# Gated layers: a head's side work in ten places between k-steps instead of thirteen

**Profile.** The page is one execution under the profiler, slowest core; times in us unless marked ns, Lnnn a source line. Parts: engine busy times, 40 slices in busy tenths (PEclk is TensorE's granted clock), DMA queues, the critical chain, the costliest instruction groups (busy, mean ns, idle before and its releaser), DMA issues.

```text
span 2710.0 us, 50454 instructions
## 1 busy us (share of the span) xinstructions
PE 2679.9 (99%) x21037; PEld 2597.0 (96%) x21037; DVE 1264.9 (47%) x1717; ACT 958.9 (35%) x1440; POOL 166.1 (6%) x182
## 2 busy tenths in 40 slices
PE   8999999999999999999999999999999999999998
PEld 7999999999888899999998899999999999999998
DVE  5555443444554554334456554433445555442442
ACT  5444321222454432222345633222234544221233
POOL 2101000001000010000112210000011101000001
PEclk9999999999999999999999999999999999999999
DMA  3222223233333222323322232232322222232232
GB/s 110 69 65 78 86 88 91 85 91 88 114 95 106 73 84 87 93 78 93 88 69 81 66 82 74 88 94 78 91 81 83 67 65 86 86 94 84 85 97 76
DMA packets 440461, 229.71 MB, mean 85 GB/s; under 512 B 15780, under 2 KB 436864, under 8 KB 440336
## 3 DMA queue, kind: packets, MB, share of 16 engines
q1 hardware_dynamic: 438688, 226.89, 28.8%
q10 hardware_dynamic: 1200, 0.59, 0.1%
q0 software_dynamic: 448, 0.45, 0.1%
HBM read 219.03 MB, written 8.87 MB: 84 GB/s over the span
## 4 chain that ended last, share of the span: by engine, by line
PE 96%; DVE 2%; ACT 1%; issue 1%; DMA 0%; SPq 0%; DVEq 0%; ACTq 0%
PE slot L1772 85%; PE aux L1740 2%; PE aux L1917 1%; PE aux L2143 1%; PE aux L2139 1%; PE aux L1999 1%; PE aux L1936 1%; PE aux L2053 1%; PE aux L1932 1%; DVE w_lo L1118 1%; DVE xg_lo L1130 0%; PE slot L2196 0%; PE slot L1780 0%; PE aux L1882 0%; PE aux L1807 0%
## 5 line engine op out<-in xcount | busy, mean ns | idle before, releaser
L1772 PE MATMUL slot<-xg_hi,w_hi 128*128 128x272 f32 x4352 | 919.9, 293 | 3.8 <-DVE gla_sq L1136 2.2
L1772 PE MATMUL slot<-xg_hi,w_lo 128*128 128x272 f32 x4352 | 900.1, 288 | 0.0
L1772 PE MATMUL slot<-xg_lo,w_hi 128*128 128x272 f32 x4352 | 897.7, 288 | 0.0
L1772 PEld LDWEIGHTS slot<-xg_hi,w_hi 128*128 128x128 f32 x4352 | 683.0, 188 | 24.5 <-issue 18.5
L1772 PEld LDWEIGHTS slot<-xg_lo,w_hi 128*128 128x128 f32 x4352 | 684.0, 189 | 0.0
L1772 PEld LDWEIGHTS slot<-xg_hi,w_lo 128*128 128x128 f32 x4352 | 680.0, 189 | 0.0
L1118 DVE TENSOR_TENSOR w_lo<-raw,w_hi 128x1024 fp32r<-128x1024 f32 (+3 forms) x368 | 479.4, 1303 | 238.8 <-ACT w_hi L591 230.5
L591 ACT ACTIVATE w_hi<-raw 128x1024 fp32r<-128x1024 f32 (+4 forms) x369 | 409.3, 1109 | 359.3 <-PE slot L1772 345.7
L1772 PE MATMUL slot<-h_hi,w_hi 128*128 128x272 f32 x1386 | 286.2, 288 | 0.0
L1772 PE MATMUL slot<-h_hi,w_lo 128*128 128x272 f32 x1386 | 285.9, 287 | 0.0
L1772 PE MATMUL slot<-h_lo,w_hi 128*128 128x272 f32 x1386 | 285.9, 287 | 0.0
(11 more groups left out here) (303 smaller groups left out, 2385.1 us busy)
## 6 DMA issues: line engine op xcount, KB each, us to landing
raw<-in_l_ffn_w_in_dram SPq DMA_DIRECT2D x176, 512.0 KB, 3.7
raw<-in_l_ffn_w_out_dram SPq DMA_DIRECT2D x64, 704.0 KB, 4.5
raw<-in_l_gla_w_in_dram SPq DMA_DIRECT2D x48, 512.0 KB, 3.7
raw<-in_l_att_w_qkv_dram SPq DMA_DIRECT2D x24, 512.0 KB, 3.7
raw<-in_l_lru_w_in_dram SPq DMA_DIRECT2D x24, 512.0 KB, 3.7
raw<-in_l_gla_w_out_dram SPq DMA_DIRECT2D x16, 512.0 KB, 3.6
raw<-in_l_lru_w_out_dram SPq DMA_DIRECT2D x7, 768.0 KB, 4.8
att_bias<-bias_scratch SPq DMA_DIRECT2D x8, 512.0 KB, 4.0
```

What stands on the lines that cost most here:

```text
L1772: ins = pe.matmul(slot[par][:, hf, 0:HALF], w[par][:, k, :], a[:, k0 + k, hf * HALF:(hf + 1) * HALF], start=(k == 0 and at == 0), stop=(k ...
```

**Timings so far.**

| what | value |
|---|---|
| time, median of 3 runs | 2711.2 us (2710.2 to 2712.86) |
| profiled execution: time, span | 2711.69 us, 2710.0 us |
| TensorE busy (matmul) | 2679.9 us, 99% of the span |
| VectorE, ScalarE, GpSimd busy | 1264.9, 958.9, 166.1 us |
| chain that ended last | PE 96%, DVE 2%, ACT 1%, issue 1% |
| mean granted TensorE clock | 0.997 of full speed |

**Task.**

```python
def gla_chunk(S, xs):
    qc, kc, vc, gc = xs
    b = jnp.cumsum(gc, axis=2)
    q_e = qc * jnp.exp(b)
    k_e = kc * jnp.exp(-b)
    a = jnp.where(causal, jnp.einsum('bhtd,bhsd->bhts', q_e, k_e), 0.0)
    o = jnp.einsum('bhts,bhsv->bhtv', a, vc) + jnp.einsum('bhtd,bhdv->bhtv', q_e, S)
    b_last = b[:, :, -1:, :]
    S_new = jnp.exp(b_last[:, :, 0, :])[..., None] * S + jnp.einsum(
        'bhsd,bhsv->bhdv', kc * jnp.exp(b_last - b), vc)
    return S_new, o

def gla_mixer(h, S0, w_in, w_gate_a, w_gate_b, b_gate, head_norm, w_out):
    q, k, v, r = jnp.split(h @ w_in, [hk, 2 * hk, 2 * hk + hv], axis=-1)
    g = jax.nn.log_sigmoid(((h @ w_gate_a) @ w_gate_b + b_gate)) / GLA_GATE_TAU
    ...
    S, o = lax.scan(gla_chunk, ...)
    o = o * lax.rsqrt(jnp.mean(o * o, axis=-1, keepdims=True) + EPS) * head_norm
    return (o * jax.nn.silu(r)) @ w_out, S
```

**Change tried.** TensorE's program turns both halves of a head's values after k-step 39, together with the sample's scores (before: the scores and the first half after 37, the second half after 39). The eight parts of a head's output come four after k-step 56 and four after 60 (before: two each after 55, 57, 59 and 61). ScalarE's program reads the two turned halves at n = 40 and n = 41 (before: 38 and 40).

```diff
@@ ScalarE, head_step
-                    if n in (38, 40):
-                        v_rows(h, (38, 40).index(n))
+                    if n in (40, 41):
+                        v_rows(h, (40, 41).index(n))
@@ TensorE, head_step
-                    if n == 37:
+                    if n == 39:
                         scores_sample(h)
                         turn_v(h, 0)
-                    if n == 39:
                         turn_v(h, 1)
@@ TensorE, head_step
-                    if n in (55, 57, 59, 61):
-                        m = 2 * (55, 57, 59, 61).index(n)
-                        for at in (m, m + 1):
-                            out(h, at // QT, at % QT)
+                    if n in (56, 60):
+                        for t in range(QT):
+                            out(h, (56, 60).index(n), t)
```

**After the run.** The kernel needs nearly the same time, 0.14% more.

The changed kernel took 2716.36 us (median of 20 runs, 2714.62 to 2718.02) against 2712.53 us for the kernel before in the same 20 (2709.96 to 2715.94). The ratio is 1.0014, 95% interval 1.0008 to 1.0020: slower by 3.8 us, between 2.2 and 5.4. That is within 0.2% at the middle, 0.4 us outside the stated range.

A forecast was written before the change was run, and what follows sets the result against it. TensorE was taken to bound the kernel, busy in 99% of the span. From 2711.2 us, less 2.1 for places no longer left, plus 3.6 of waits at gates, came about 2712.7 us, range 2709.0 to 2716.0.

The forecast's parts named there:

- the wait: At the next head's gate matmul, TensorE waits about 0.6 us in three later heads of two layers: 3.6 us.
- the saving: TensorE leaves three fewer places per head in eight heads, at most 0.1 us each; counted as 2.1 us less.
- The wait of 1.4 us: At the gate matmuls, a late conversion or slow handover to TensorE makes each wait 1.4 us: kernel 2717.5 us.
- The states needed by the output halves: At the two output places, the needed states are done in time in either order; no cost.
- the later mask of the sample: In a head's other work, the delayed mask of the sample has slack; no cost.

**Why the prediction missed: the wait came, the saving did not.**

The main cause: the changed kernel is slower because TensorE waits at the gate matmul of six heads, and nothing was won against it. (The gate matmul is the next head's first; a place is a stop between two k-steps of the layer's input product, where TensorE works a head's own matmuls.) Each gate came 0.51 us late and cost 0.57 us with the slower restart, 0.60 us by the distance from gate to gate; six make 3.4 to 3.6 us of the 3.8 measured (2.2 to 5.4). With ScalarE's two reads of the turned values put ahead of its weight conversion again, and all else of the change kept, the wait was gone and the kernel took 2712.1 us beside 2712.3 for the kernel before.

*The wait.* The prediction said that the gate would wait 0.6 us in six heads, 3.6 us, because ScalarE would convert weights between its two reads of the turned values. That step held, and so did its cause. That the size came so close is partly luck. The copies were due to end 2.1 to 2.2 us after the k-steps resume and ended at 1.95 (142.56 less 140.61), as the first read began 0.09 us sooner than forecast and the conversion held ScalarE for 0.94 us instead of 1.0. What the sum left out made up for it: 0.14 us from the last copy to the gate, and 0.06 us of slower restart. The wait of 1.4 us that was named as the strongest way to a slower kernel did not come, as the conversion followed the first read at once.

The wait takes the merged turn and the order together. With the turns merged and the reads ahead of the conversion, no gate waited. With the order alone changed and the turns left in two places, the gate cost 0.15 us more: the conversion began while the second half was being turned and was about two thirds done (0.66 of 0.96 us) when that ended.

ScalarE worked in program order. In the changed kernel it stood idle until 140.12 for the first half to be turned, though the conversion behind that read needs only its weights and the end of the k-step ahead, at 139.32; with the order alone changed, the conversion began 0.10 us after that end, so here it would have been free from about 139.42 (an estimate). It began at 140.62, and the second read followed straight behind it, 0.71 us after the last turn had ended. The Trainium skill, "TensorE: Matmul & The Clock Gate", section "Architectural detail: the array is 16× 32×32, not 1× 128×128", calls ScalarE's queue a strict first-in first-out one; this trace agrees, with the 0.7 us from 139.42 to 140.12 in which ScalarE did not take the later work.

*The saving: the step that failed.* The prediction took from the rows that the first pair of matmuls after a place lasts 0.08 to 0.1 us longer, counted that as lost at each of three places in eight heads, and set 2.1 us against the wait. Measured it is nothing that shows: one head's output added 6.34 us to TensorE's time in four places, 6.33 in two, and 6.34 in eight, which was tried by itself; the turns of the values, with the sample's scores, added 1.53 us in two places and 1.52 in one. The 0.08 us at the exit is real, but the entry gives it back: behind a k-step's matmuls of 272 columns the first two matmuls of an output part take 0.22 us, behind another part's matmuls of 64 columns 0.27, and the last four before the exit take 0.37 instead of 0.40. Only the exit was priced, from one side of the boundary.

The rows also hint at why. A weight load of the output part lasts 0.19 us in the trace, more than the 0.09 to 0.10 us that a matmul of 64 columns takes on average, and loads run beside matmuls: of the span, matmuls cover 99% and loads 96%. The Trainium skill, "TensorE: Matmul & The Clock Gate", section "Back-to-back issue gap", says that in a stream of loads and matmuls the spacing is set by both, pipelined; the 0.22 and 0.27 us of this trace would fit that. That the loads are the reason was argued, not tried.

*The rest of the sum.* The states needed by the output halves came in time, and the later mask of the sample held nothing up, as predicted: no other wait of TensorE in the kernel after is new. The forecast of 2712.7 us rested on 2711.2 us, the median of three runs; over twenty the kernel before took 2712.5, and that is 1.3 of the 3.7 us by which the forecast fell short. The saving that was not there is 2.1 more, and the remaining 0.2 lies within the interval of the measurement. Had either of the two been right, the time would have fallen inside the stated range. A net loss of 1.5 us had been forecast and 3.8 was measured.

Open: whether the order alone costs anything that can be timed. Its trace shows 0.9 us at the gates; its median is 1.8 us over the kernel before, with an interval from -0.5 to 4.6.

**What to carry to other kernels.**

When work is merged into fewer places on the bounding engine, follow each result to who reads it and who waits for that reader: here the two halves were turned 0.75 us apart instead of 2.26, another engine's program then had a job of 0.94 us between two reads, and the slack of 0.30 us at the next use was gone. Price a switch between kinds of work over the whole cycle, from the last unit ahead to the second unit after, and not by the slow unit at one edge; compare each unit at the edge with the same unit in the middle of a run. A change worth 2 us of 2711 needs a base from more than three runs, as their median was 1.3 us off.

**What the runs showed of the hardware.**

The number of switches between products of the split weights and the narrow matmuls of a head cost TensorE nothing that shows here: two, four or eight places of the same eight parts took 6.33 to 6.34 us. A short wait showed smaller in the idle column than it cost: 0.35 us idle in the gate's row, 0.51 us by starts, 0.57 us with the restart. From the end of ScalarE's last copy to the start of the matmul that waited for it passed 0.14 us.
